# Sparse stage of a two-layer decoder step: scores in two sets of banks from pair 19 on, and the first exponential ahead of the scaling

## Chip, cores and metric

The kernel runs on one core of one Trainium2 chip. The metric is the device time of one execution in microseconds (us).

## What is computed

Two decoder layers run for a prompt of 512 tokens and for 8 sample sequences of one new token each, over a paged cache of 1024 earlier tokens. Each layer adds three groups of heads (stick-breaking attention, retention, native sparse attention) and then a squared-ReLU feed-forward part. The change lies in the sparse attention. Cut to that part, for one block of 128 queries:

```python
s = einsum('btgrd,bngd->btgrn', qg, kcmp) * scale          # branch 0: compressed keys
p = where(vmask, softmax(where(vmask, s, NEG)), 0.0)
o_cmp = einsum('btgrn,bngd->btgrd', p, vcmp)
...
s2 = where(m2, einsum('btgrd,btgnjd->btgrnj', qg, kg) * scale, NEG)
o_slc = einsum('btgrnj,btgnjd->btgrd', softmax(s2), vg)    # branch 1: selected keys
...
p = softmax(where(m, einsum('btgrd,bsgd->btgrs', qg, k) / sqrt(HEAD_DIM), NEG))
o = einsum('btgrs,bsgd->btgrd', p, v)                      # branch 2: window
...
o_nsa = sum(o_nsa3 * n_g[..., None], axis=-2)              # gated sum of the branches
```

There are 8 query heads in 2 groups, so a group has 4 heads (r = 0 to 3). In the kernel the gate is multiplied into the factor by which the exponentials are scaled.

## The kernel before

A layer has four stages, each a block in which every engine runs its own list of instructions in order, with waits on semaphores between the lists: projections, stick-breaking attention with retention, sparse attention, and the output projection with the feed-forward part (here "the mixing stage"). A loop runs them twice.

In the sparse stage two programs share the engines: `prompt_sparse`, and `sample_cached` for the 8 sample sequences. `in_turn` weaves their steps together: one step of each in turn for 34 turns, and from then on (VALUES_FROM) two prompt steps to one sample step.

**Pairs.** The prompt's work is a list of 36 units, called pairs here: `pairs[u]` is a query tile qt, a branch br and a head r within the group, and it handles that head in both groups (g = 0 and 1). The query tiles come in the order 3, 2, 1, 0, with 9 pairs each: one for the compressed branch (all 8 heads at once), then four for the selected and four for the window branch. A pair reads (qt + 1) * 128 keys, so its rows are 512 wide for pairs 0 to 8, 384 for 9 to 17, 256 for 18 to 26 and 128 for 27 to 35. Pairs 18 and 27 are compressed ones.

**The steps of a pair.** For pair u, in the names and lines of the code:

- `scores(pe, u)` (TensorE, L1350 the mask, L1354 the products) writes the scores of g = 0 and 1 to the PSUM banks `bank(u, 0)` and `bank(u, 1)`, which are banks 0 and 1 for every pair. So it first waits until both exponentials of pair u - 1 have read them (`exp_done` at 2 * u).
- `largest(u)` (VectorE, L1510) reduces each row of a bank to its maximum.
- `exp(u, 0)` and `exp(u, 1)` (ScalarE, L1422) read a bank and write the exponentials to `prob`, with row sums.
- `norm(u)` (VectorE, L1494 and L1495) makes gate over sum from both row sums.
- `scale(u, 0)` and `scale(u, 1)` (ScalarE, L1432) multiply the rows by that.
- `turn(pe, u, 0)` and `turn(pe, u, 1)` (TensorE, L1369) transpose the scaled rows into banks 2 and 3.
- `copy(u, 0)` and `copy(u, 1)` (ScalarE, L1449, L1453 or L1454) take them to SBUF.
- `values(pe, u)` (TensorE, L1390, L1383 for the compressed branch) multiplies by the values into bank 5, once for two heads. At the end of a query tile ScalarE takes bank 5 out (L1473).

**The order around the change** is written by hand in three loops over u. TensorE: scores(u), turn(u-1, 0), turn(u-1, 1), values(u-2), then a step of the sample program. ScalarE: scale(u-1, 0), scale(u-1, 1), exp(u, 0), copy(u-1, 0), exp(u, 1), copy(u-1, 1). VectorE: norm(u-1), largest(u). Each list is worked off in order.

From turn 34 on, which is pair 17, the sample program has on TensorE only the products with the gathered values left: 16 steps (L1715, L1718), one behind each of the pairs 16 to 31 or so, and then one last step that picks rows (L1728, L1731) through bank 6. Bank 7 and bank 6 serve earlier sample steps, bank 4 their sums.

Of the kernel before, what the change touches and what calls it, by code (L numbers as in the profile page):

```python
# [14 lines left out]
P = 128  # L15
# [44 lines left out]
N_FIRST = CONST_AT["neg_suffix"][0]  # L60
SEMS_EVEN, SEMS_ODD = 80, 50
VALUES_FROM = 34
CMP_BUFS = 4


# [64 lines left out]
class Decoder:  # L130
# [1171 lines left out]
    def prompt_sparse(self):  # L1302
# [4 lines left out]
        qk_done, nmax_ready, exp_done, w_ready, normed, turned, copied = (  # L1307
            self.sem(s) for s in ("ns_qk", "ns_negmax", "ns_exp", "ns_weight", "ns_normed", "ns_turned", "ns_copied"))
# [13 lines left out]
        U = len(pairs)  # L1322
        group, ends = [], []
        for qt, br, r in pairs:
            group.append(len(ends))
            if r in (None, 1, 3):
                ends.append(len(group) - 1)
        bank = lambda u, g: self.ps[:, g, :]
        turn_bank = lambda g: self.ps[:, 2 + g, :]
        slot = lambda u, g: (2 * u + g) % 4  # L1330

# [1 line left out]

        def scores(pe, u):
            qt, br, r = pairs[u]
            if u >= 1:
                pe.wait_ge(exp_done, 2 * u)
            if br == 0:
                s = bank(u, 0)
                mask = self.cmp_neg_b[:, qt * 16:qt * 16 + 16].unsqueeze(1).broadcast_to([P, 8, 16])  # L1340
                pe.matmul(s[:, 0:P], self.ident_b[:], mask, start=True, stop=True, skip_group_check=True)
                for q in range(4):
                    ins = pe.matmul(s[:, 0:P].rearrange("p (g r n) -> p r g n", g=2, r=4)[:, q],
                                    self.tt[:, T_NQ + q, qt * P:(qt + 1) * P], self.k_diag, start=False,
                                    stop=True, skip_group_check=True)
                ins.then_inc(qk_done, 2)
                return
            nk = (qt + 1) * P
            for g in range(2):
                pe.matmul(bank(u, g)[:, nk - P:nk], self.ident_b[:], self.nsa_neg_b[:], start=True, stop=True,  # L1350
                          skip_group_check=True)
            for g in range(2):
                p = slice(g * HD, (g + 1) * HD)
                pe.matmul(bank(u, g)[:, 0:nk], self.tt[p, T_NQ + r, qt * P:(qt + 1) * P],  # L1354
                          self.tt[p, (T_SK, T_WK)[br - 1], 0:nk], start=False, stop=True, skip_group_check=True
                          ).then_inc(qk_done, 1)
# [51 lines left out]
        def act_steps(act):  # L1408
            def exp(u, g):
                qt, br, r = pairs[u]  # L1410
                if br == 0 and g == 1:
                    return
                nk = (qt + 1) * P
                k = 2 * u + g
                act.wait_ge(nmax_ready, k + (2 if br == 0 else 1))
                if k >= 4:
                    act.wait_ge(turned, k - 3)
                pr = prob[slot(u, g)]
                if br == 0:
                    act.activation(pr[:, 0:P], pr[:, 0:P], ACT.Exp).then_inc(exp_done, 2)  # L1420
                else:
                    act.activation(pr[:, 0:nk], bank(u, g)[:, 0:nk], ACT.Exp, bias=nmax[slot(u, g)],  # L1422
                                   accum_out=rsum[:, slot(u, g):slot(u, g) + 1]).then_inc(exp_done, 1)

            def scale(w, g):
                qt, br, r = pairs[w]
                if br == 0:
                    return
                k = slot(w, g)
                pr = prob[k][:, 0:(qt + 1) * P]  # L1430
                act.wait_ge(w_ready, w + 1)
                act.activation(pr, pr, ACT.Copy, scale=rcp[:, k:k + 1]).then_inc(normed, 1)  # L1432

            def copy(w, g):
                qt, br, r = pairs[w]
                if br == 0 and g == 1:
                    return
                n = group[w]
                act.wait_ge(turned, 2 * w + (2 if br == 0 else g + 1))
                if n >= 2:  # L1440
                    act.wait_ge(pv_done, n - 1)
                if br == 0:
                    act.activation(ptc[n % 2], turn_bank(0)[:, 0:P], ACT.Copy).then_inc(copied, 2)
                    return
                cols_of = slice((r % 2) * P, (r % 2 + 1) * P)
                nb, dst = qt + 1, pt[n % 2][g]
                src = turn_bank(g)[:, 0:nb * P]
                if nb in (2, 4):
                    ins = act.activation(dst[:, 0:nb // 2, :, cols_of], src.rearrange("p (t b x) -> p t b x", b=2, x=P),  # L1449
                                         ACT.Copy)  # L1450
                else:
                    if nb == 3:
                        act.activation(dst[:, 0, :, cols_of], src[:, 0:2 * P].rearrange("p (b x) -> p b x", b=2), ACT.Copy)  # L1453
                    ins = act.activation(dst[:, nb // 2, 0, cols_of], src[:, (nb - 1) * P:nb * P], ACT.Copy)  # L1454
                ins.then_inc(copied, 1)

            for u in range(U + 3):
                if 1 <= u <= U:
                    scale(u - 1, 0)
                    scale(u - 1, 1)  # L1460
                if u < U:
                    exp(u, 0)
                yield
                if 1 <= u <= U:
                    copy(u - 1, 0)
                if u < U:
                    exp(u, 1)
                if 1 <= u <= U:
                    copy(u - 1, 1)
                if u >= 3 and (u == U + 2 or pairs[u - 2][1] == 0):  # L1470
                    qt = pairs[u - 3][0]
                    act.wait_ge(pv_done, 5 * (turns.index(qt) + 1))
                    act.activation(self.xtv[:, 4:8, cols(qt)], self.ps[:, 5, :].rearrange("p (r q) -> p r q", r=4), ACT.Copy  # L1473
                                   ).then_inc(o_read, 1)
                yield
# [47 lines left out]
    def sample_cached(self):  # L1523
# [57 lines left out]
        o_kept = unused[:, 2048:2560]  # L1581
# [30 lines left out]
        U = len(units)  # L1612
# [5 lines left out]
        def pe_steps(pe):  # L1618
            for u in range(U + 1):
                if u < U:  # L1620
# [4 lines left out]
                    for j, piece in enumerate(pieces):  # L1625
                        ins = pe.transpose(self.ps[:, 7, j * P:(j + 1) * P], piece, ident)
# [3 lines left out]
                if u >= 1:  # L1630
# [4 lines left out]
                    for c in range(2):  # L1635
                        ins = pe.matmul(self.ps[c * R:(c + 1) * R, bank, at:at + 256], q_slc[:, b, :],
                                        kt[w % 2][:, c * 256:(c + 1) * 256], start=(b == 0 and at == 0),
                                        stop=(b == NB - 1), skip_group_check=True)
# [6 lines left out]
            for j, blk in enumerate((T_SK, T_WK)):  # L1645
                ins = pe.matmul(self.ps[0:R, 6, 256 + 8 * j:264 + 8 * j], q64, self.tt[:, blk, SEQ:TOK], start=True,
                                stop=True, skip_group_check=True)
# [11 lines left out]
            for i in range(7, -1, -1):  # L1659
                row = lsb[:, i * 32:(i + 1) * 32].unsqueeze(1)  # L1660
                ins = pe.matmul(cum[:, 0:(i + 1) * 32], self.c("neg_suffix"), row.broadcast_to([P, i + 1, 32]),
                                start=(i == 7), stop=True, skip_group_check=True)
                if i < 7:
                    ins = pe.matmul(cum[:, (i + 1) * 32:256], self.c("neg_later"), row.broadcast_to([P, 7 - i, 32]),
                                    start=False, stop=True, skip_group_check=True)
# [4 lines left out]
            for i in range(8):  # L1670
                ins = pe.transpose(self.ps[:, 7, i * R:(i + 1) * R], pslc[:, i * P:(i + 1) * P], ident[0:R, 0:R])
# [8 lines left out]
            for j, dg in enumerate((d_slc, d_win)):  # L1680
                ins = pe.matmul(self.ps[0:NB, 7, 384 + j * R:384 + (j + 1) * R], self.c("seq_ind")[0:R], dg,
                                start=True, stop=True, skip_group_check=True)
# [8 lines left out]
            for f in range(2):  # L1691
                for k, v0 in enumerate((S_V, W_V)):
                    pe.matmul(out_nsa(0, f), p_new[:, k * R + f * 32:k * R + (f + 1) * 32], pj[0:NB, 4, v0:v0 + P],
                              start=False, stop=False, skip_group_check=True)
            self.wait_item(pe, IT_VW)
            w = self.slot(IT_VW)
            for b in range(NB):
                for j in range(4):
                    ins = pe.matmul(out_nsa(j, b // 4), nsa_own(win_pad, 4, b, j),
                                    w[:, (b * 4 + j) * P:(b * 4 + j + 1) * P], start=False, stop=False,  # L1700
                                    skip_group_check=True)
# [23 lines left out]

            pe.wait_ge(kept, 1)
            for x in range(2):
                pe.matmul(self.ps[:, 6, 8 * x:8 * x + 8], o_kept[:, x * P:(x + 1) * P], self.c("pick_seq"), start=True,  # L1728
                          stop=True, skip_group_check=True)
            for f in range(2):  # L1730
                ins = pe.matmul(self.ps[:, 6, 16 + 16 * f:32 + 16 * f], o_kept[:, 256 + f * P:256 + (f + 1) * P],  # L1731
                                self.c("pick_head"), start=True, stop=True, skip_group_check=True)
            ins.then_inc(picked, 1)
            yield
# [24 lines left out]
        def dve_steps(dve):  # L1759
# [109 lines left out]
            yield  # L1869
            yield  # L1870
            dve.wait_ge(picked, 1)
            dve.tensor_copy(self.o_sample, self.ps[:, 6, 0:48])
            yield

        def act_steps(act):
# [523 lines left out]
```

## Time and profile before

| what | us |
|---|---|
| median of 3 runs | 1884.0 (1882.71 to 1889.55) |
| the profiled execution, its own time | 1879.55 |
| its span, first to last instruction | 1877.8 |

The rows below are from the profiled execution, so sums are made against 1879.55 us, of which 1.75 us lie outside the span. The sparse stage of the first layer takes some 180 us of the span (from about 303 us on), that of the second begins some 922 us later; the pairs that the change touches are worked on from about 431 us and 1352.5 us. In a row of instructions the bracket is the idle time of the engine just before, and what ended it. A busy TensorE says little on how near it is to its peak.

### The profile page before, as it was taken

Reading aid. Unit: us, or ns where it says so; the run is one execution under the profiler, and the core shown is the slowest. Engines: PE = TensorE matmul, PEld = TensorE weight load, DVE = VectorE, ACT = ScalarE, POOL = GpSimd, SP = SyncE. Lnnn points to the kernel's source line nnn. Section 1 sums busy time; section 2 is a strip of 40 time slices with the busy share of each in tenths; the row PEclk is TensorE's granted clock in tenths of the full one; section 3 lists DMA queues with packets and bytes.
Section 4 is the critical chain, followed back from the end, with each engine's and each line's share of the span. In section 5 each row is a group of like instructions: output and inputs, shape, how many; then the busy total and the mean of one; then the engine's idle time right before and its main releaser. Section 6 shows DMA issues by size and latency. Waiting matters only on the chain. (4 is left out here: it accounts for less than half of the span.)

```text
span 1877.8 us, 24981 instructions
## 1 busy us (share of the span) xinstructions
PE 1728.2 (92%) x9202; PEld 1384.3 (74%) x9202; DVE 897.5 (48%) x1721; ACT 517.3 (28%) x1309; POOL 550.8 (29%) x750
## 2 busy tenths in 40 slices
PE   6999877788889999999989998787889899999998
PEld 5888754445678888888878887444548788888887
DVE  4258355863554434343324655568435543444433
ACT  2121344456422201111111223355562211111102
POOL 0466201622122222222307461036112222121223
PEclk7999977989899999999999998798899999999999
DMA  6641041537322222222256214036371222222223
GB/s 215 232 173 46 1 126 71 183 117 246 92 90 90 90 84 72 73 87 90 90 170 218 90 41 106 21 124 236 112 236 46 78 73 75 89 90 90 90 90 136
DMA packets 107961, 210.25 MB, mean 112 GB/s; under 512 B 28160, under 2 KB 37168, under 8 KB 103360
## 3 DMA queue, kind: packets, MB, share of 16 engines
q1 hardware_dynamic: 92976, 141.52, 22.3%
q0 software_dynamic: 13824, 67.12, 10.2%
q8 instruction: 76, 1.25, 0.3%
q14 instruction: 45, 0.37, 0.1%
q10 hardware_dynamic: 1040, 0.00, 0.0%
HBM read 199.93 MB, written 17.06 MB: 116 GB/s over the span
## 5 line engine op out<-in xcount | busy, mean ns | idle before, releaser
L550 PE MATMUL ps<-xt,ring 128*128 128x260 f32 x1536 | 349.4, 386 | 8.8 <-DVE xt L709 8.8
L550 PEld LDWEIGHTS ps<-xt,ring 128*128 128x128 f32 x1536 | 291.0, 192 | 54.2 <-issue 9.9
L2207 ACT ACTIVATE tt<-ps 128x260 f32<-128x260 f32 x108 | 41.8, 387 | 354.9 <-PE ps L2103 236.2
L2207 ACT ACTIVATE scr<-ps 128x260 f32<-128x260 f32 x108 | 41.8, 387 | 354.7 <-PE ps L2103 228.1
L644 ACT ACTIVATE tt<-ps 128x520 f32<-128x520 f32 x48 | 29.0, 603 | 313.7 <-PE ps L550 313.7
L729 DVE TENSOR_REDUCE big<-tt 128x128 f32<-128x1024 f32 x32 | 61.5, 1945 | 108.0 <-POOL tt L790 56.6
L1510 DVE TENSOR_REDUCE small<-ps 128x1 f32<-128x512 f32 (+3 forms) x128 | 56.8, 486 | 89.5 <-PE ps L1354 89.5
L2149 POOL TENSOR_TENSOR x_fm<-x_fm,scr 128x260 f32<-128x260 f32 x60 | 50.7, 845 | 157.8 <-DVE scr L2362 54.2
L2149 POOL TENSOR_TENSOR x_fm<-x_fm,tt 128x260 f32<-128x260 f32 x58 | 47.9, 826 | 164.4 <-DVE tt L2362 71.2
L1369 PEld LDWEIGHTS ps<-cst,xt 128*128 128x128 f32 x328 | 39.1, 153 | 73.9 <-ACT xt L1432 46.5
L2049 PE MATMUL ps<-big,ring 128*128 128x260 f32 x384 | 92.3, 382 | 0.0
L2039 PE MATMUL ps<-big,ring 128*128 128x260 f32 x384 | 92.3, 382 | 0.0
L2069 PE MATMUL ps<-big,ring 128*128 128x260 f32 x384 | 92.0, 382 | 0.0
L1369 PE MATMUL ps<-cst,xt 128*128 128x128 f32 x328 | 65.4, 314 | 28.5 <-ACT xt L1432 19.2
L1422 ACT ACTIVATE xt<-ps,small 128x512 f32<-128x512 f32 (+3 forms) x128 | 67.4, 526 | 69.7 <-DVE small L1510 68.9
L2069 PEld LDWEIGHTS ps<-big,ring 128*128 128x128 f32 x384 | 73.0, 190 | 11.2
L2039 PEld LDWEIGHTS ps<-big,ring 128*128 128x128 f32 x384 | 73.0, 190 | 11.2
L2049 PEld LDWEIGHTS ps<-big,ring 128*128 128x128 f32 x384 | 72.9, 190 | 11.3
L1432 ACT ACTIVATE xt<-xt,small 128x512 f32<-128x512 f32 (+3 forms) x128 | 64.9, 557 | 33.4 <-DVE small L1495 33.4
L1922 POOL TENSOR_TENSOR tt<-ring,tt 128x1024 f32<-128x1024 f32 (+1 forms) x32 | 58.0, 1819 | 52.1 <-DVE scr L1756 38.3
L286 POOL DMA_INDIRECT ring<-in_cache_sb_k,row_i x16 | 15.7, 979 | 150.7 <-POOLq L900 136.7
L2175 POOL TENSOR_TENSOR big<-big 128x260 f32<-128x260 f32 x16 | 11.8, 736 | 161.6 <-ACT big L2212 161.6
(431 smaller groups left out, 3564.6 us busy)
## 6 DMA issues: line engine op xcount, KB each, us to landing
ring<-in_w_up SPq DMA_DIRECT2D x16, 2048.0 KB, 8.3
ring<-in_w_down SPq DMA_DIRECT2D x16, 2048.0 KB, 7.8
ring<-in_w_in SPq DMA_DIRECT2D x15, 2048.0 KB, 10.6
ring<-in_state_win_k SPq DMA_DIRECT2D x2, 2048.0 KB, 8.3
ring<-in_state_win_v SPq DMA_DIRECT2D x2, 2048.0 KB, 10.1
ring<-in_w_out SPq DMA_DIRECT2D x4, 1024.0 KB, 6.2
ring<-in_w_out SPq DMA_DIRECT2D x8, 512.0 KB, 9.0
out_s_win_k<-in_state_win_k SPq DMA_DIRECT2D x2, 2044.0 KB
```

The lines of the kernel that those rows point to most:

```text
L550: ins = pe.matmul(self.ps[:, 2 * (u % 2) + half, 0:H], w[:, k, f * P:(f + 1) * P], self.xtv[:, k, half * H:(half + 1) * H], start=(k == 0) ...
L729: dve.tensor_reduce(c_sum[i % 2], self.cmp_buffer(i).rearrange("p (i n) -> p n i", i=8), AXX, ALU.add).then_inc(c_summed, 1)
L1369: ins = pe.transpose(turn_bank(g)[:, b * P:(b + 1) * P], prob[slot(w, g)][:, b * P:(b + 1) * P], self.c("ident"))
L1422: act.activation(pr[:, 0:nk], bank(u, g)[:, 0:nk], ACT.Exp, bias=nmax[slot(u, g)], accum_out=rsum[:, slot(u, g):slot(u, g) + 1]).then_inc( ...
L1432: act.activation(pr, pr, ACT.Copy, scale=rcp[:, k:k + 1]).then_inc(normed, 1)
L1510: dve.tensor_reduce(nmax[slot(u, g)], bank(u, g)[:, 0:(qt + 1) * P], AXX, ALU.max, negate=True).then_inc(nmax_ready, 1)
L1922: pool.tensor_tensor(prod[half][:, 0:n * 256].rearrange("p (i n) -> p i n", i=n), self.slot(IT_K + b)[:, half * 1024:half * 1024 + n * 256 ...
L2039: ins = pe.matmul(bank(u, 0), w[:, lo(k), 0, :], mv[:, lo(k), h0], start=(k == 0), stop=True, skip_group_check=True)
L2049: ins = pe.matmul(bank(u, 1), w[:, hi(k), 0, :], mv[:, hi(k), h0], start=(k == 0), stop=True, skip_group_check=True)
L2069: ins = pe.matmul(bank(u, 0), w[:, hi(k), 1, :], tv[:, 3, k, :], start=False, stop=True, skip_group_check=True)
L2149: pool.tensor_tensor(x, x, t, ALU.add).then_inc(done, 1)
L2207: act.activation(tmp(u, j), bank(u, 0), ACT.Copy).then_inc(done, 1)
```

## The change

It has three parts, which all begin with pair 19 (PAIRED_FROM):

- Odd pairs write their scores to banks 6 and 7, even pairs to 0 and 1. `scores(u)` therefore waits for the exponentials of pair u - 2 and not of pair u - 1.
- On ScalarE `exp(u, 0)` stands ahead of `scale(u-1, 0)` and `scale(u-1, 1)`.
- The last step of the sample program uses bank 4 in place of bank 6.

No instruction is added or removed.

```diff
+PAIRED_FROM = 19
...
-        bank = lambda u, g: self.ps[:, g, :]
+        bank = lambda u, g: self.ps[:, g + (6 if u >= PAIRED_FROM and u % 2 else 0), :]
...
         def scores(pe, u):
             qt, br, r = pairs[u]
-            if u >= 1:
+            if u >= PAIRED_FROM:
+                pe.wait_ge(exp_done, 2 * (u - 1))
+            elif u >= 1:
                 pe.wait_ge(exp_done, 2 * u)
...
             for u in range(U + 3):
+                if PAIRED_FROM <= u < U:
+                    exp(u, 0)
                 if 1 <= u <= U:
                     scale(u - 1, 0)
                     scale(u - 1, 1)
-                if u < U:
+                if u < PAIRED_FROM:
                     exp(u, 0)
                 yield
...
-                pe.matmul(self.ps[:, 6, 8 * x:8 * x + 8], o_kept[:, x * P:(x + 1) * P], self.c("pick_seq"), start=True,
+                pe.matmul(self.ps[:, 4, 8 * x:8 * x + 8], o_kept[:, x * P:(x + 1) * P], self.c("pick_seq"), start=True,
...
-                ins = pe.matmul(self.ps[:, 6, 16 + 16 * f:32 + 16 * f], o_kept[:, 256 + f * P:256 + (f + 1) * P],
+                ins = pe.matmul(self.ps[:, 4, 16 + 16 * f:32 + 16 * f], o_kept[:, 256 + f * P:256 + (f + 1) * P],
...
-            dve.tensor_copy(self.o_sample, self.ps[:, 6, 0:48])
+            dve.tensor_copy(self.o_sample, self.ps[:, 4, 0:48])
```

On ScalarE, among the 256-wide pairs, the list before reads as follows. L1432 is scale, L1422 exp, L1449 copy; xt holds `prob`, big the copies, ps the banks.

```order
L1432 ACTIVATE xt<-xt,small 128x256 x2
L1422 ACTIVATE xt,small<-ps,small 128x256
L1449 ACTIVATE big<-ps 128x2x128
L1422 ACTIVATE xt,small<-ps,small 128x256
L1449 ACTIVATE big<-ps 128x2x128
L1432 ACTIVATE xt<-xt,small 128x256 x2
L1422 ACTIVATE xt,small<-ps,small 128x256
```

In the list of the changed kernel at the same place, lines stand 3 further down (L1435 scale, L1425 exp, L1452 copy).

```order
L1425 ACTIVATE xt,small<-ps,small 128x256
L1435 ACTIVATE xt<-xt,small 128x256 x2
L1452 ACTIVATE big<-ps 128x2x128
L1425 ACTIVATE xt,small<-ps,small 128x256
L1452 ACTIVATE big<-ps 128x2x128
L1425 ACTIVATE xt,small<-ps,small 128x256
L1435 ACTIVATE xt<-xt,small 128x256 x2
```

The two scalings of a pair stood ahead of the next pair's first exponential, and stand behind it now; the rest keeps its order.

On TensorE at the same pairs the list of the changed kernel is this (even2 is the semaphore `exp_done`, even4 counts the scaled rows, even6 the copies; L1353 and L1357 are scores, L1372 turn, L1720 and L1723 the sample step).

```order
L1353 MATMUL ps<-nsa_neg_b,ident_b 128x128 [waits even2]
L1353 MATMUL ps<-nsa_neg_b,ident_b 128x128
L1357 MATMUL ps<-tt 128x256 x2
L1372 MATMUL ps<-cst,xt 128x128 [waits even6,even4]
L1372 MATMUL ps<-cst,xt 128x128
L1372 MATMUL ps<-cst,xt 128x128 [waits even6,even4]
L1372 MATMUL ps<-cst,xt 128x128
L1720 MATMUL ps<-ring,tt 32x256 [waits slot1_slc_gathered,slot1_sb_gathered]
L1720 MATMUL ps<-ring,tt 32x256 x3
L1723 MATMUL ps<-ring,tt 32x128 x4
```

Nothing has moved on TensorE: before, the same rows stand in the same order. What has changed there is the number that the wait on even2 asks for, and the banks.

## Rows read from the trace of the kernel before

**Rows 1.** Head of the page: the span.

```profile
span 1877.8 us, 24981 instructions
```

**Rows 2.** Busy time by stretch; then granted clock (of 1.0), DMA share, GB/s.

```profile
303.00:431.00 128.00, 105.94 (x737) 61.92 (x739) 82.53 (x165) 67.02 (x172) 55.98 (x49) 0.88 0.43 153
431.00:462.00 31.00, 27.26 (x278) 15.02 (x274) 10.22 (x40) 20.64 (x67) 7.49 (x8) 0.94 0.67 239
438.00:441.00 3.00, 3.00 (x26) 1.57 (x14) 0.61 (x2) 0.15 (x1) 0.00 (x0) 0.50 0.54 209
1352.50:1383.50 31.00, 27.26 (x278) 15.01 (x274) 10.26 (x41) 20.64 (x67) 7.49 (x8) 0.94 0.67 240
...
```

**Rows 3.** Timeline, pairs 22 to 24: start, length (us), engine, line, [idle before <-releaser].

```profile
...
443.60 0.47 ACT L1422 ACTIVATE xt<-ps,small 128x256 f32<-128x256 f32 x1
...
443.90 1.08 PE L1390 MATMUL ps<-big 128*64 128x256 f32 x8
...
444.91 0.64 PE L1715 MATMUL ps<-ring,tt 128*32 128x256 f32 x8
...
445.70 0.29 PE L1350 MATMUL ps<-nsa_neg_b,ident_b 128*128 128x128 bf16 x2
...
446.55 0.66 PE L1369 MATMUL ps<-cst,xt 128*128 128x128 f32 x4
446.65 0.76 DVE L1510 TENSOR_REDUCE small<-ps 128x1 f32<-128x256 f32 x2 [1.36 <-PE ps L1354]
447.11 0.47 ACT L1422 ACTIVATE xt<-ps,small 128x256 f32<-128x256 f32 x1 [0.87 <-DVE small L1510]
...
447.13 0.64 PE L1715 MATMUL ps<-ring,tt 128*32 128x256 f32 x8
...
447.57 0.37 ACT L1449 ACTIVATE big<-ps 128x256 f32<-128x256 f32 x1
...
447.84 0.47 ACT L1422 ACTIVATE xt<-ps,small 128x256 f32<-128x256 f32 x1
...
448.43 0.17 DVE L1494 RECIPROCAL small<-small 128x2 f32<-128x2 f32 x1 [1.03 <-ACT xt L1422]
...
448.46 0.28 PE L1350 MATMUL ps<-nsa_neg_b,ident_b 128*128 128x128 bf16 x2 [0.47 <-ACT xt L1422]
...
448.83 0.91 ACT L1432 ACTIVATE xt<-xt,small 128x256 f32<-128x256 f32 x2 [0.15 <-DVE small L1495]
...
449.79 0.20 PEld L1369 LDWEIGHTS ps<-cst,xt 128*128 128x128 f32 x2 [0.20 <-ACT xt L1432]
449.87 0.48 ACT L1422 ACTIVATE xt<-ps,small 128x256 f32<-128x256 f32 x1
...
```

**Rows 4.** Timeline of a sample step and of pair 21, in the stretch from 438 to 441 us.

```profile
...
437.63 0.82 PE L1715 MATMUL ps<-ring,tt 128*32 128x256 f32 x8
...
438.81 0.40 PE L1350 MATMUL ps<-nsa_neg_b,ident_b 128*128 128x128 bf16 x2
...
440.39 0.76 DVE L1510 TENSOR_REDUCE small<-ps 128x1 f32<-128x256 f32 x2 [4.33 <-PE ps L1354]
...
```

**Rows 5.** Timeline of the 128-wide pairs, 30 to 32.

```profile
...
469.67 0.37 ACT L1422 ACTIVATE xt<-ps,small 128x128 f32<-128x128 f32 x1 [2.48 <-DVE small L1510]
...
470.69 0.29 PE L1350 MATMUL ps<-nsa_neg_b,ident_b 128*128 128x128 bf16 x2 [0.23 <-ACT xt L1422]
...
471.07 0.69 ACT L1432 ACTIVATE xt<-xt,small 128x128 f32<-128x128 f32 x2 [0.26 <-DVE small L1495]
471.43 0.49 DVE L1510 TENSOR_REDUCE small<-ps 128x1 f32<-128x128 f32 x2 [0.40 <-PE ps L1354]
...
471.76 0.37 ACT L1422 ACTIVATE xt<-ps,small 128x128 f32<-128x128 f32 x1
471.81 0.14 PEld L1369 LDWEIGHTS ps<-cst,xt 128*128 128x128 f32 x1 [0.15 <-ACT xt L1432]
...
474.51 0.37 ACT L1422 ACTIVATE xt<-ps,small 128x128 f32<-128x128 f32 x1 [0.66 <-DVE small L1510]
...
```

## The prediction

> **What bounds the stretch now.** I read the head of the page for the span [rows 1], then the busy time by stretch to see how full the engines are where the change acts, then the timeline there, instruction by instruction, because the question is which wait ends last in each pair.
>
> The stretches show TensorE busy for 27.26 of the 31.00 us in which the 256-wide pairs run, ScalarE for 20.64 and VectorE for 10.22, and both layers alike to a hundredth [rows 2], so what is worked out for one layer counts twice. The timeline shows how one pair releases the next [rows 3]. From exp(22, 0) to exp(23, 0) it takes 447.11 - 443.60 = 3.51 us, from exp(23, 0) to exp(24, 0) 449.87 - 447.11 = 2.76 us. The two differ in what holds the scores up:
>
> - Ahead of scores(23) TensorE has values(20), from 443.90, and a sample step, from 444.91. The scores start at 445.70 with no idle time: TensorE itself is late.
> - Ahead of scores(24) there is only the sample step from 447.13. A sample step takes 445.70 - 444.91 = 0.79 us, so TensorE is through at about 447.92, and the scores start at 448.46 after 0.47 us of idle time that ScalarE's L1422 ended. That is the wait on `exp_done`, the one that the change takes away.
>
> Meanwhile scale(23) starts at 448.83, ahead of exp(24, 0) at 449.87: it runs while TensorE writes scores and VectorE looks for maxima. Its time costs nothing now, because this work covers it.
>
> **The change, part by part.**
>
> *The banks.* Scores(u) may go ahead of exp(u-1, 1). The wait removed is 0.47 us in a pair such as 24, and nothing in one such as 23. But the maxima of pair u still stand behind norm(u-1) on VectorE, which starts 448.43 - 447.84 = 0.59 us after exp(u-1, 1) does. Alone, this part is worth at most 0.47 us in half the pairs.
>
> *The exponential ahead of the scaling.* The list of TensorE is unchanged, and in it turn(u-1) stands behind scores(u) and ahead of scores(u+1). turn(u-1) needs scale(u-1), which now stands behind exp(u, 0), which needs the maximum of scores(u). So there is a closed ring with all of one pair in it: scores(u), maximum, exp(u, 0), both scalings, the second transposes, perhaps values, the sample step, scores(u+1). Before, the scaling waited for norm(u-1) alone and ran beside the scores and maxima of the next pair. The cover is gone, and what is late next is the sample step and scores(u+1), which queue behind the transposes.
>
> The ring for a 256-wide pair, from [rows 3]:
>
> - exp to the next instruction on ScalarE, 447.11 to 447.57: 0.46
> - start of the scalings to the second half of the transposes, 448.83 to 449.79: 0.96
> - that half, of the four from 446.55 to 447.13: 0.29
> - sample step: 0.79
> - start of scores to the maximum, 445.70 to 446.65: 0.95
> - maximum to exp, 446.65 to 447.11: 0.46
>
> Sum 3.91 us against 2.76: +1.15. With values (443.90 to 444.91: 1.01) it is 4.92 against 3.51: +1.41.
>
> For 128 wide [rows 5]: exp and its sum take some 0.10 less (0.37 against 0.47 for the instruction), so 0.36; scaling to second transposes 471.07 to 471.81, 0.74; the half transposes some 0.18 (an estimate, from half the columns); sample step 0.79; scores to maximum 470.69 to 471.43, 0.74; maximum to exp 0.33. Sum 3.14, against 471.76 - 469.67 = 2.09 without values now; with values it is 474.51 - 471.76 = 2.75 now. I take +1.05 for both, values adding about as much before as after.
>
> Per layer, the steps from one first exponential to the next: 19 to 20 and 28 to 29 follow a compressed pair, which has no scalings: 0. Five wide ones without values (20, 21, 23, 25, 27 as the first of the two): 5 x 1.15 = 5.75. Three with (22, 24, 26): 3 x 1.41 = 4.23. Four narrow ones (29, 30, 31, 33): 4 x 1.05 = 4.20. Two narrow ones without a sample step (32, 34): 3.14 - 0.79 - 2.09 = 0.26 each, 0.52. Sum 14.7 us a layer, 29.4 us for both. Nothing behind can take it back: the next stage begins when this one's last pair is through.
>
> *Bank 4 in place of bank 6* moves no instruction and adds no wait: the sums in bank 4 have been read when that step starts. It would cost something only if that read were late, which the step waits for in either kernel. No gain can come of it: 0. No transfer is issued otherwise; the gathers for the sample steps are asked for by the steps themselves, and with slower pairs they have more time.
>
> *The clock.* In the new ring TensorE stands idle from the end of the scores (0.85 us, 445.70 to 446.55) through maximum, exp and the first scaling. Scores to second transposes is 0.95 + 0.46 + 0.46 + 0.96 = 2.83, less 0.85 for the scores and 0.29 for the first half: about 1.7 us of 3.9 idle, 57% busy, where 88% are busy now. The granted clock is 0.94 in that stretch, and 0.88 in the one before it, which is busy for 105.94 of 128 us, 83% [rows 2]; between the levels 1.0 (2.4 GHz) and 0.5 (1.2 GHz) a mean of 0.88 is 24% of the time at the lower one. What that costs a pair is seen where the clock is 0.50, from 438 to 441 us [rows 2]: sample step 437.63 to 438.81, 1.18 in place of 0.79; scores to maximum 438.81 to 440.39, 1.58 in place of 0.95 [rows 4]. That is +1.02, up to +2.0 where values (at most doubled) come in; 1.5 on average. Bounds for the 28 longer steps of both layers: none hit, 0; all hit, 42 us. Being emptier than the stretch with 24% at the lower clock, I take 30%: 28 x 1.5 x 0.3 = 13 us.
>
> Sum: 1879.55 + 29.4 + 13 = 1922 us for the profiled execution. It lies 4.45 us below the median of the runs shown, so against that median 1926 us.
>
> *A rule that speaks for the change.* The wait of 0.47 us ahead of scores(24) is there in every pair that has no values [rows 3]. The Trainium skill, in Perfetto Trace Analysis, section Optimizing Tensor Performance, says that independent matmul groups should rotate through different PSUM banks, so that reading one out overlaps the next group's matmuls. By that rule this change would pay; it is the rule of the fourth case below. The trace agrees that such a wait exists, but what comes between two groups of scores here, the transposes that need the scaling, is not independent of them.
>
> **The rivals.**
>
> 1. *Forecast: the ring, with the lower clock in some pairs.* 1926 us, 0.58.
> 2. *The ring at full clock throughout.* 1884 + 29.4 = 1913 us. For it: in the stretch now the clock is 0.94, with TensorE waiting in every second pair. Against it: the 24% above. 0.20.
> 3. *The ring, with the lower clock in most pairs.* 1884 + 29.4 + 42 = 1955 us. For it: 57% busy is far less than any stretch in rows 2. Against it: at the lower clock TensorE's own work takes longer, so its busy share rises again. 0.14.
> 4. *Faster: the exponentials set the pace.* If TensorE had room enough that late transposes delayed nothing, the loop would be exp(u-1, 1), norm, maxima, exp(u, 0): 0.59 (447.84 to 448.43), at most 0.40 for norm (448.43 to 448.83), 0.46, together 1.45 where now it is 449.87 - 447.84 = 2.03. That is 0.58 less in at most 32 steps of both layers, 19 us: 1865 us. The place is the wait ahead of scores such as scores(24). The second transposes now start 449.79 - 447.84 = 1.95 after exp(u-1, 1); they would start 1.45 + 0.46 + 0.96 = 2.87 after it, 0.92 later. TensorE's room there is 448.46 - 447.92 = 0.54. Above 0.92 this case would hold; it does not. The rule of the Trainium skill quoted above leads here. 0.04.
> 5. *Nothing changes.* If scores(u) were never waited for and the scalings were ready before TensorE got to the transposes, both edits would be covered: 1884 us. The pairs with values come near it on the first count, but the scalings now start after the maximum, so not on the second. 0.04.
>
> **How the numbers follow.** The predicted time is that of case 1, 1926 us. Case 2 at 1913 belongs in the range, with 5 us below for steps that overlap more than I think; case 3 lies outside, and its lower part, with 0.6 of the steps at the lower clock, is 1884 + 29.4 + 25 = 1938; halfway on to 1955 is 1947, where I end: 1908 to 1947. A measurement of this kernel tells about 0.5% (9.4 us) from no change. Slower by more: cases 1 to 3, 0.92. Within: case 5, 0.04. Faster by more: case 4, 0.04.
>
> **What would show it.** In the profile of the changed kernel, the timeline of pairs 21 to 26 should have TensorE's transposes waiting for the scalings in every pair, over 1 us each time; scores should start straight behind the sample step, never behind an exponential; ScalarE should run exp, scale, scale, then stand idle for the transposes before a copy. First exponentials should lie 3.9 and 4.9 us apart in turn, more where the granted clock reads 0.5. If they lie 2.8 and 3.5 apart, or the idle time of the transposes stays at 0.4, the ring is not the bound and I am wrong. If the stretch's clock stays at 0.94, case 2 holds.

## The result and the profile after

| kernel | median us (lowest to highest) | ratio to before, 95% interval |
|---|---|---|
| before, runs beside it | 1884.8 (1882.71 to 1889.55), 4 runs | |
| changed | 1947.53 (1938.37 to 1949.69), 4 runs | 1.032, 1.0281 to 1.0358 |

The change makes the kernel 3.2% slower. The median lies 21.5 us above the forecast of 1926 us and 0.5 us above the top of its range; taken as a ratio to the 1884.0 us from which the forecast was made, 1.032 gives 1944 us, 3 us below that top. The profiled execution took 1946.89 us. Its span is 67.3 us longer than that in [rows 1], as the head of the page and the clock in 40 slices show:

```profile
span 1945.1 us, 24981 instructions
PE 1768.8 (91%) x9202; PEld 1403.4 (72%) x9202; DVE 897.3 (46%) x1721; ACT 518.8 (27%) x1309; POOL 551.6 (28%) x750
PEclk8999978886799999999999997798867999999999
```

Before, the same two lines were these:

```profile
PE 1728.2 (92%) x9202; PEld 1384.3 (74%) x9202; DVE 897.5 (48%) x1721; ACT 517.3 (28%) x1309; POOL 550.8 (29%) x750
PEclk7999977989899999999999998798899999999999
```

Instructions are as many as before. TensorE is busy for 40.6 us more although it has the same work, which suggests that part of that work ran at a lower clock.

Where the time went is read from one event that every pair has, the start of exp(u, 0), as the prediction did. From exp(19, 0) to exp(35, 0) it took 50.53 us in the first layer before and 50.50 in the second, 101.0 in all (the two rows of before for the first layer are further down). After, it took 80.80 and 81.60, 162.4 in all. So 61.4 of the 67.3 us lie between these two events. First the busy time of the two halves of that stretch (19 to 27 and 27 to 35) in both layers, then in the first layer the single steps from exp(19, 0) to exp(26, 0). The columns are the stretch, its length, the busy time of PE, PEld, DVE, ACT and POOL with instructions, then the granted clock, the DMA share and GB/s:

```profile
431.11:477.91 46.80, 34.10 (x251) 16.73 (x247) 8.77 (x33) 19.00 (x62) 7.49 (x8) 0.71 0.44 157
477.91:511.91 34.00, 24.66 (x177) 13.91 (x177) 7.84 (x37) 14.46 (x59) 0.00 (x0) 0.72 0.65 186
1386.80:1430.71 43.91, 31.20 (x251) 15.62 (x247) 8.79 (x33) 19.00 (x62) 7.49 (x8) 0.81 0.48 168
1430.71:1468.40 37.69, 28.45 (x177) 15.60 (x177) 7.93 (x37) 14.46 (x60) 0.00 (x0) 0.55 0.60 169
...
431.11:434.46 3.35, 2.86 (x34) 1.38 (x30) 1.08 (x5) 1.19 (x6) 0.94 (x1) 1.00 0.77 308
434.46:442.45 7.99, 5.11 (x34) 3.04 (x34) 1.07 (x5) 2.96 (x9) 0.94 (x1) 0.79 0.57 198
442.45:446.43 3.98, 2.48 (x26) 1.24 (x26) 1.08 (x5) 2.48 (x8) 0.94 (x1) 1.00 0.02 4
446.43:453.00 6.57, 5.06 (x34) 2.20 (x34) 1.09 (x5) 2.48 (x9) 0.93 (x1) 0.74 0.68 239
453.00:458.04 5.04, 3.54 (x26) 1.56 (x26) 1.08 (x5) 2.48 (x9) 1.38 (x2) 0.70 0.04 10
458.04:465.48 7.44, 5.94 (x34) 2.61 (x34) 1.07 (x5) 2.47 (x8) 0.49 (x1) 0.50 0.56 205
465.48:471.02 5.54, 4.04 (x26) 1.83 (x26) 1.08 (x5) 2.48 (x8) 1.36 (x2) 0.50 0.05 7
```

Two things are to be seen. The step from pair 21 to pair 22 ran at full clock and took 3.98 us: this is the ring of the prediction, 3.91, where it was 2.76 [rows 3]. The step from 25 to 26 is the same work at a clock of 0.50 and took 5.54. So there are two losses, one on top of the other, and the stretches read 0.55 to 0.81 where [rows 2] reads 0.94.

The timeline from exp(21, 0) on shows the ring itself (start, duration, engine, line, tiles; the bracket is idle time and what ended it). After, L1425 is exp, L1435 scale, L1372 the transposes, L1452 the copy, L1720 and L1723 the sample step, L1353 and L1357 the scores, L1515 the maxima:

```profile
442.45 0.47 ACT L1425 ACTIVATE xt<-ps,small 128x256 f32<-128x256 f32 x1 [4.91 <-DVE small L1515]
442.92 0.90 ACT L1435 ACTIVATE xt<-xt,small 128x256 f32<-128x256 f32 x2
443.47 0.84 PE L1372 MATMUL ps<-cst,xt 128*128 128x128 f32 x4 [1.51 <-ACT xt L1435]
443.94 0.38 ACT L1452 ACTIVATE big<-ps 128x256 f32<-128x256 f32 x1
444.23 0.64 PE L1720 MATMUL ps<-ring,tt 128*32 128x256 f32 x8
445.02 0.29 PE L1353 MATMUL ps<-nsa_neg_b,ident_b 128*128 128x128 bf16 x2
445.97 0.76 DVE L1515 TENSOR_REDUCE small<-ps 128x1 f32<-128x256 f32 x2 [0.80 <-PE ps L1357]
446.43 0.47 ACT L1425 ACTIVATE xt<-ps,small 128x256 f32<-128x256 f32 x1 [1.38 <-DVE small L1515]
```

The transposes waited 1.51 us for the scalings, which stand behind the exponential. Sample step and scores(22) are queued behind them and start one straight after the other; the scores wait for no exponential any more (no bracket at 445.02). The maximum and the next exponential wait for those scores, and the ring is closed. The table of waits, from 431 to 514 us (total, times, longest), sums it up:

```profile
ACT xt L1425 <- DVE small L1515: 41.0, 16, 4.9
PEld ps L1372 <- ACT xt L1435: 27.3, 24, 2.2
PE ps L1372 <- ACT xt L1435: 20.3, 15, 1.6
```

Before, from 431 to 486 us, the first was 12.9 us, and for scalings the matmuls of the transposes (PE) waited 0.8 us, once, and their weight loads (PEld) 5.6 us; the same table of the kernel before (L1422 exp, L1510 maxima, L1369 transposes, L1432 scale):

```profile
ACT xt L1422 <- DVE small L1510: 12.9, 10, 3.6
PEld ps L1369 <- ACT xt L1432: 5.6, 16, 1.3
PE ps L1369 <- ACT xt L1432: 0.8, 1, 0.8
```

### The profile page after: what moved, and what is told of

It reads as the page before. It is cut to its first block and busy times, and to the rows that moved or that the text cites. A ratio compares the mean times of both kernels' runs of the same rounds, so it can differ in the third digit from the quotient of the medians.

```text
span 1945.1 us, 24981 instructions
## 1 busy us (share of the span) xinstructions
PE 1768.8 (91%) x9202; PEld 1403.4 (72%) x9202; DVE 897.3 (46%) x1721; ACT 518.8 (27%) x1309; POOL 551.6 (28%) x750
## 5 line engine op out<-in xcount | busy, mean ns | idle before, releaser
L1372 PE MATMUL ps<-cst,xt 128*128 128x128 f32 x328 | 71.3, 333 | 65.5 <-ACT xt L1435 58.4
L1372 PEld LDWEIGHTS ps<-cst,xt 128*128 128x128 f32 x328 | 40.8, 157 | 117.1 <-ACT xt L1435 91.7
L1515 DVE TENSOR_REDUCE small<-ps 128x1 f32<-128x512 f32 (+3 forms) x128 | 56.8, 485 | 121.6 <-PE ps L1357 121.5
L1425 ACT ACTIVATE xt<-ps,small 128x512 f32<-128x512 f32 (+3 forms) x128 | 67.2, 525 | 127.1 <-DVE small L1515 126.9
L1435 ACT ACTIVATE xt<-xt,small 128x512 f32<-128x512 f32 (+3 forms) x128 | 64.5, 553 | 27.3 <-DVE small L1500 27.2
L1393 PE MATMUL ps<-big 128*64 128x256 f32 x320 | 60.4, 525 | 0.7 <-ACT big L1457 0.7
L1357 PE MATMUL ps<-tt 64*128 64x512 f32 (+3 forms) x256 | 61.0, 560 | 0.0
```

The costliest lines, as they stand in the source:

```text
L1372: ins = pe.transpose(turn_bank(g)[:, b * P:(b + 1) * P], prob[slot(w, g)][:, b * P:(b + 1) * P], self.c("ident"))
L1393: ins = pe.matmul(self.ps[g * HD:(g + 1) * HD, 5, rp * 256:(rp + 1) * 256], pj[:, b, v0:v0 + HD], pt[n % 2][g][:, b // 2, b % 2, :], start ...
```

## The experiments

The theory: moving the exponential ahead of the scalings closes the ring, the second set of banks neither helps nor harms, and what the ring doesn't explain is the lower clock of a TensorE that the ring leaves partly idle. The rivals: that the banks have a part in the loss; that the clock has none, so that more work on TensorE can only cost; that the exponential ahead of the scaling costs wherever the scores stand; and that, once the scores stand elsewhere, its place doesn't matter. Four of the kernels (the banks only, the exponential first only, the three or two products, the scores earlier with the exponential first) were measured beside one set of runs of the kernel before (median 1884.7 us, 19 runs), the other three beside another (1886.03 us, 11 runs).

| kernel | median us (lowest to highest) | ratio to before, 95% interval | pairs 19 to 35, us, layers 1 and 2 |
|---|---|---|---|
| banks only | 1883.03 (1878.94 to 1886.43) | 0.9996, 0.9981 to 1.0011 | 50.57, 50.63 |
| exponential first only | 1944.09 (1943.47 to 1944.87) | 1.0314, 1.0283 to 1.0346 | 82.21, 74.68 |
| changed, with products to fill the gap | 1923.99 (1922.63 to 1924.21) | 1.0209, 1.0178 to 1.024 | 64.57, 64.57 |
| changed, with one such product | 1926.77 (1925.23 to 1927.24) | 1.0223, 1.0194 to 1.0252 | 68.04, 68.02 |
| changed, scores earlier | 1879.94 (1879.13 to 1883.41) | 0.998, 0.9965 to 0.9995 | 46.64, 46.72 |
| scores earlier, scaling first | 1866.76 (1864.63 to 1871.23) | 0.9905, 0.9882 to 0.9928 | 42.74, 42.71 |
| the same, values last | 1866.72 (1862.9 to 1868.31) | 0.9902, 0.988 to 0.9924 | 42.16, 42.13 |

The last column doesn't carry over whole to the kernel's time: outside these pairs the profiled executions are 0.4 to 14.8 us longer than that of the kernel before. What lies there is taken up with the filled gap and under "The rest".

### The banks alone

The changed kernel with ScalarE's list as before:

```diff
             for u in range(U + 3):
-                if PAIRED_FROM <= u < U:
-                    exp(u, 0)
                 if 1 <= u <= U:
                     scale(u - 1, 0)
                     scale(u - 1, 1)
-                if u < PAIRED_FROM:
+                if u < U:
                     exp(u, 0)
```

> The change without its second part: banks and the looser wait, but scalings ahead of the first exponential as before. Theory 1 (the ring that the order on ScalarE closes): no ring, so about the time of the kernel before, 1880 to 1888 us; scores start without waiting for an exponential, and the first exponentials stay 2.5 to 3.7 us apart. Rival A (the other banks or the looser wait cost the time): 1920 us or more. Rival B (rotating banks alone pays, 0.47 us in half the pairs): about 1876 us.

Measured: 1883.03 us, ratio 0.9996 (0.9981 to 1.0011), no difference. The timeline shows where the 0.47 us of [rows 3] went (L1718 and L1721 are the sample step here, L1393 the values):

```profile
448.28 0.47 ACT L1425 ACTIVATE xt<-ps,small 128x256 f32<-128x256 f32 x1
448.37 0.29 PE L1353 MATMUL ps<-nsa_neg_b,ident_b 128*128 128x128 bf16 x2
449.27 0.91 ACT L1435 ACTIVATE xt<-xt,small 128x256 f32<-128x256 f32 x2 [0.15 <-DVE small L1498]
449.83 0.84 PE L1372 MATMUL ps<-cst,xt 128*128 128x128 f32 x4 [0.55 <-ACT xt L1435]
450.60 1.08 PE L1393 MATMUL ps<-big 128*64 128x256 f32 x8
```

The scores start without waiting, but the transposes behind them wait 0.55 us for the scaling, which stands behind exp(u, 1) and the norm as before. Values and the next sample step start that much later. So the step without values took 2.54 us and the one with values 3.72, together 6.26, against 2.76 + 3.51 = 6.27 in [rows 3]: the wait has moved by one place in TensorE's list.

### The exponential first alone

The kernel before with this as its only edit:

```diff
             for u in range(U + 3):
+                if PAIRED_FROM <= u < U:
+                    exp(u, 0)
                 if 1 <= u <= U:
                     scale(u - 1, 0)
                     scale(u - 1, 1)
-                if u < U:
+                if u < PAIRED_FROM:
                     exp(u, 0)
```

> The kernel before with the order on ScalarE alone changed from pair 19 on, banks and waits as before. Theory 1: the ring is closed by the order alone, so the whole loss is here: 1940 to 1955 us, plain wide pairs 3.9 to 4.0 us apart at full clock. Rival A (banks): 1884 us. Rival C (the loss needs both parts together): between, 1895 to 1930 us.

Measured: 1944.09 us, ratio 1.0314 (1.0283 to 1.0346), the loss of the whole change. The banks have no part in it that shows. Busy time by stretch, pairs 19 to 27 of the first and of the second layer:

```profile
434.12:480.91 46.79, 34.09 (x251) 16.74 (x247) 8.78 (x33) 18.97 (x63) 7.49 (x8) 0.71 0.45 158
1389.74:1432.24 42.50, 29.79 (x251) 15.08 (x247) 8.79 (x33) 18.98 (x63) 7.49 (x8) 0.84 0.49 173
```

Both layers issue the same instructions, yet they differ by 4.29 us here, and by 7.5 us up to pair 35. The clock is another, 0.71 and 0.84, and TensorE's busy time differs by 4.30 us, as much as the stretch; VectorE, ScalarE and GpSimd are busy alike to 0.01 us. That separates the part of the loss that is fixed by the program's order from one that isn't.

### Products that fill the gap

To the changed kernel, products are added on TensorE between the scores and the transposes, which nobody reads: three for a 256-wide pair and two for a 128-wide one, about as long as the gap, and none behind a compressed pair. They wait for what has long been copied, so that they start without a wait of their own:

```diff
                     scores(pe, u)
+                if PAIRED_FROM < u < U and pairs[u - 1][1] > 0:
+                    pe.wait_ge(copied, 2 * u - 3)
+                    for _ in range(3 if pairs[u][0] == 1 else 2):
+                        pe.matmul(turn_bank(0)[:, 256:512], self.c("ident"), self.tt[:, T_NQ, 0:256], start=True, stop=True,
+                                  skip_group_check=True)
                 if 1 <= u <= U:
```

> The changed kernel with three (wide pairs) or two (narrow) extra products of 256 columns, whose result nobody reads, between scores(u) and the first transposes, where TensorE otherwise waits: it adds work that the outputs do not need. Theory 1 with the clock: of the 63 us lost, 29 are the ring and the rest, some 33, the lower clock; the extra work fills the wait, so the granted clock in the stretch goes from about 0.75 to above 0.9 and the time falls to 1905 to 1925 us. Rival D (the rest is a longer ring, not the clock): the time stays at 1947 us or grows with the added work, 1947 to 1990 us.

Measured: 1923.99 us, ratio 1.0209 (1.0178 to 1.024): with 148 more matmul instructions the kernel is 23.5 us faster than the changed one (the kernels before beside the two took 1884.7 and 1884.8 us). Busy time of the two halves of the stretch, first layer, and the timeline of one ring with values, L1405 being the added products, L1430 exp:

```profile
432.73:469.98 37.25, 35.78 (x297) 21.02 (x293) 8.78 (x33) 19.00 (x63) 7.51 (x8) 1.00 0.55 198
469.98:497.30 27.32, 24.85 (x205) 14.91 (x204) 7.75 (x37) 14.46 (x60) 0.00 (x0) 1.00 0.83 233
```

```profile
446.55 0.47 ACT L1430 ACTIVATE xt<-ps,small 128x256 f32<-128x256 f32 x1 [1.38 <-DVE small L1520]
447.57 0.84 PE L1372 MATMUL ps<-cst,xt 128*128 128x128 f32 x4
448.34 1.08 PE L1393 MATMUL ps<-big 128*64 128x256 f32 x8
450.99 1.56 PE L1405 MATMUL ps<-tt,cst 128*128 128x256 f32 x6
451.55 0.47 ACT L1430 ACTIVATE xt<-ps,small 128x256 f32<-128x256 f32 x1 [2.39 <-DVE small L1520]
```

The clock is 1.00 throughout. The transposes start 1.02 us behind the exponential, as in the timeline after the change (443.47 - 442.45), with no idle time of PE in front of them now. Steps without values take 3.98 us and those with values 5.00 (451.55 - 446.55), and the stretch takes 64.57 us in each layer, 129.1 in all. That is the ring alone: 129.1 - 101.0 = 28.1 us. The changed kernel needs 162.4, so 33.3 us more, on the same order with fewer products: this is the lower clock, and the rival by which more work could only cost falls. A part of this run's time lies elsewhere: its span is 42.9 us longer than before, 14.8 more than the ring, and those lie ahead of pair 19 (1.7), between pair 35 and pair 19 of the next layer (6.3), and behind the last (6.8), where, but for the last scalings, the program has no edit. Some 5 us of them are lost in the mixing stages, 2.5 and 2.6 us, where the clock is lower than before: in the second ten microseconds behind the stretch it reads 0.81, 0.95 before, and in the 40 us that begin 40 us behind it 0.91, 0.96 before (first layer). How that comes about isn't settled, nor is all of the rest.

### One such product

The same with one product in each gap:

```diff
-                    for _ in range(3 if pairs[u][0] == 1 else 2):
+                    for _ in range(1):
```

> The changed kernel with one extra product of 256 columns a pair in TensorE's wait, where an earlier run had three or two (1924 us); its result is not read. Theory with the clock: less of the wait is filled, so the clock holds in part of the stretch: granted clock between 0.75 and 1.0 and a time between 1924 and 1947 us. Rival D (the extra work helps in another way than by the clock): the clock stays near 0.75 while the time falls.

Measured: 1926.77 us, ratio 1.0223 (1.0194 to 1.0252). Busy time of the two halves, first layer:

```profile
432.20:470.96 38.76, 30.98 (x267) 16.18 (x263) 8.78 (x33) 18.98 (x62) 7.48 (x8) 0.96 0.54 190
470.96:500.24 29.28, 24.43 (x190) 13.77 (x191) 7.83 (x37) 14.44 (x59) 0.00 (x0) 0.89 0.78 217
```

The steps between full tiles are again 3.98 and 5.00 us; what is longer than with more products are two steps at the beginning of a tile (8.00 for 6.49 and 7.01 for 5.50) and the last (2.86 for 2.42). 68.04 + 68.02 = 136.1 us: one product of 256 columns in each gap gives back 26.3 of the 33.3 us. Outside the pairs this run too is longer than before, by 10.7 us.

### The scores earlier

If the ring is what costs, it should become shorter by taking out of it what needn't be in it. In the changed kernel scores(u + 1) are put straight behind the transposes of pair u - 1, ahead of values(u - 2) and of the sample step; the looser wait of the second set of banks allows that:

```diff
             for u in range(U + 2):
-                if u < U:
+                if u <= PAIRED_FROM:
                     scores(pe, u)
...
                     turn(pe, u - 1, 1)
+                if PAIRED_FROM <= u < U - 1:
+                    scores(pe, u + 1)
                 if u >= 2:
```

> The changed kernel with scores(u+1) moved on TensorE to stand straight behind turn(u-1), ahead of values and the sample step, from pair 19 on; ScalarE keeps the first exponential ahead of the scalings. Theory 1: values and sample step leave the ring and run while VectorE and ScalarE work on the next pair; the worked-out loops give about the time of the kernel before, 1880 to 1895 us, first exponentials some 3.3 us apart in the wide pairs. Rival E (the exponential ahead of the scaling costs by itself, on ScalarE, whatever TensorE does): 1930 us or more.

Measured: 1879.94 us, ratio 0.998 (0.9965 to 0.9995). The loss is gone with the exponential still ahead of the scalings, so that order costs the 3% only with the scores where they were. In the timeline L1427 is exp, L1437 scale:

```profile
447.33 0.47 ACT L1427 ACTIVATE xt<-ps,small 128x256 f32<-128x256 f32 x1 [0.49 <-DVE small L1517]
448.35 0.84 PE L1372 MATMUL ps<-cst,xt 128*128 128x128 f32 x4 [0.90 <-ACT xt L1437]
449.02 0.28 PE L1353 MATMUL ps<-nsa_neg_b,ident_b 128*128 128x128 bf16 x2
450.42 0.47 ACT L1427 ACTIVATE xt<-ps,small 128x256 f32<-128x256 f32 x1 [0.49 <-DVE small L1517]
```

The transposes still wait, 0.90 us, and 450.42 - 447.33 = 3.09 us is the prediction's ring without its sample step, 3.91 - 0.79 = 3.12. Sample step and values run in the gap, and the clock of pairs 19 to 27 is 1.00. Two steady steps are still 3.09 + 3.32 = 6.41, more than the 6.27 before; most of the gain over before lies in the steps 19 to 22, at a tile's beginning, 9.11 us against 12.58. In both layers the pairs take 7.7 us less than before (93.4 and 101.0), but the span of the profiled execution, 1877.4 us, is 0.4 us less than before: 7.3 us are lost again outside the pairs.

### Scores earlier, and the scaling first again

The same order on TensorE, with ScalarE's list as in the kernel before (the edit shown under the banks alone).

> Banks and looser wait of the change, scores(u+1) straight behind turn(u-1) on TensorE from pair 19 on, scalings ahead of the first exponential as before. Theory 1: rotating banks pays once the scores stand where the looser wait lets them start early, and the scaling runs beside them: by the loops some 5 us a layer less than before, 1873 to 1880 us, and 2 to 6 us less than with the first exponential ahead (1880 us). Rival F (the order on ScalarE is indifferent once TensorE's is mended): 1880 us, as with the exponential ahead.

Measured: 1866.76 us, ratio 0.9905 (0.9882 to 0.9928), faster than both kernels and by more than was expected of it. In the timeline L1437 is scale, L1427 exp, L1393 the values:

```profile
446.95 0.91 ACT L1437 ACTIVATE xt<-xt,small 128x256 f32<-128x256 f32 x2 [0.15 <-DVE small L1500]
447.51 0.84 PE L1372 MATMUL ps<-cst,xt 128*128 128x128 f32 x4
447.77 0.45 ACT L1427 ACTIVATE xt<-ps,small 128x256 f32<-128x256 f32 x1
448.19 0.28 PE L1353 MATMUL ps<-nsa_neg_b,ident_b 128*128 128x128 bf16 x2
449.03 1.08 PE L1393 MATMUL ps<-big 128*64 128x256 f32 x8
449.47 0.91 ACT L1437 ACTIVATE xt<-xt,small 128x256 f32<-128x256 f32 x2 [0.16 <-DVE small L1500]
450.28 0.46 ACT L1427 ACTIVATE xt<-ps,small 128x256 f32<-128x256 f32 x1
```

TensorE no longer stands in front of any of these, and ScalarE passes from scale to exp without a gap. From 446.95 to 449.47 ScalarE is idle for the 0.16 us of the last bracket alone, so in this step its own list has become the limit. A step without values is 450.28 - 447.77 = 2.51 us, one with values 3.11, together 5.62 against 6.27. From pair 19 to 35 it is 42.74 us, 3.9 less than with the exponential first: the scaling belongs in front, and its place does matter.

### The values last

The same with values(u - 3) at the beginning of the next step, behind the sample step:

```diff
                 if u <= PAIRED_FROM:
                     scores(pe, u)
+                else:
+                    values(pe, u - 3)
...
-                if u >= 2:
+                if 2 <= u < PAIRED_FROM:
                     values(pe, u - 2)
                 yield
+            values(pe, U - 1)
```

> As the kernel of the run before, with values(u-2) moved behind the sample step as well, so that TensorE's list is transposes, scores of the next pair, sample step, values. Theory 1: another 1.5 us a layer less, 1870 to 1878 us. Rival F: no difference beyond 0.2%, 1876 to 1882 us.

Measured: 1866.72 us, ratio 0.9902 (0.988 to 0.9924), the same as without it. Inside the stretch 0.6 us a layer are gained: two steps at the beginning of a tile are 0.94 us shorter (2.94 instead of 3.88, 2.62 instead of 3.56), the last one is 1.3 longer.

## Why the prediction was right or wrong

**The direction and its mechanism were right.** The exponential ahead of the scaling alone gives the loss (1.0314), the banks alone nothing (0.9996). The waits are where they were foreseen: transposes for scalings, 1.51 us in the pair shown and 1.16 to 1.55 in all 15 of them from 431 to 514 us, scores straight behind the sample step, ScalarE for the maximum. One sign did not come: ScalarE was to stand idle for the transposes before a copy. In the pair shown it doesn't (the scalings end at 443.82, the copy starts at 443.94), and from 431 to 514 us it does so 7 times, 2.2 us in all.

**The ring's term was right.** Forecast 29.4 us in both layers, measured 28.1 at full clock. By steps: 3.98 without values for 3.91, 5.00 with them for 4.92; the narrow pairs, with a price taken from a subtraction and an estimate, took 3.21 for 3.14. By the same steps it is partly luck that the sums agree. The step from pair 20 to pair 21 was counted at 1.15 us and costs nothing (6.49 us against 6.48 before in the first layer): TensorE waits there for ScalarE to take bank 5 out, ahead of the compressed branch's values, 2.10 us before and 1.38 with filled gaps, which the prediction left out. That from 28 to 29 is 0.27 us shorter than before instead of equal, and that from 29 to 30 costs 0.82 for 1.05. Against these, that from 27 to 28 costs 1.48 for 1.15, and most others came out 0.06 to 0.09 us dearer than worked out.

**The banks were worth 0, as far as the sum goes.** "At most 0.47 us in half the pairs" was the bound, and the reading under it was off: in the first layer before, scores from pair 19 on wait for an exponential five times, 0.23 to 1.02 us (ahead of pairs 24, 26, 31, 33 and 35), not in every pair without values. The runs show that the transposes take over that wait (0.55 us in the pair shown). Bank 4 for bank 6 wasn't tried by itself; the kernel with the banks alone has it and is no slower, and the fastest kernels have it.

**The step that failed is the clock's share: "Being emptier than the stretch with 24% at the lower clock, I take 30%".** The term was 13 us and measured 33.3 (162.4 - 129.1). Its other factor held: set against the steps of the kernel with filled gaps, 24 of the 32 steps of both layers are over 0.1 us longer, 11 in the first and 13 in the second, by 1.39 us on average where I had 1.5. The number of such steps was wrong, three in four instead of 8.4 of 28. In time, between the levels 1.0 and 0.5, the mean of 0.71 in the first layer is 58% at the lower one, and that of 0.69 in the second (0.81 and 0.55, weighted by length) 62%. The bounds I had put down, 0 and 42 us, hold it; I chose near the lower one because the only row from which I took a share was that of a fuller stretch. The kernel before itself warns against reading it from the busy share: its pairs 19 to 27 and 27 to 35 were

```profile
431.02:460.12 29.10, 26.02 (x263) 14.31 (x263) 8.80 (x33) 19.79 (x65) 7.49 (x8) 0.94 0.68 242
460.12:481.55 21.43, 16.39 (x174) 9.50 (x162) 7.85 (x37) 13.87 (x59) 0.00 (x0) 1.00 0.94 267
```

so 89% busy at 0.94 and 76% busy at 1.00, while one product in each gap makes 83% busy at 0.89.

**The rest.** 67.3 - 61.4 = 5.9 us of the span lie outside pairs 19 to 35, of which 3.9 between the layers and 2.0 at the end. I had put nothing there. 1.9 of them are the ring's end: from exp(35, 0) to the first transposes of the mixing stage it takes 5.12 us before and 6.08 after, in each layer, for the scalings of pair 34 now stand behind that exponential. The other kernels bear this out: 5.1 us where the scaling is first, 6.1 where the exponential is, 5.7 and 5.8 with three or two products in the gaps. Then the mixing stage, laid beside that of before product by product, falls back by 2.9 us in the first layer and 2.4 in the second, in two places where its products take up to twice as long: the clock reads 0.76 and 0.80 in the second ten microseconds behind exp(35, 0), 0.95 before, and 0.91 in the 40 us that begin 40 us behind it, 0.96 before. That is the lower clock again, outside the pairs; why it falls there stays open. 1.4 us come back behind the last product, and stretches that no edit touches differ by 1 to 3 us between runs. Ring 28.1, clock in the pairs 33.3 and the rest 5.9 make up the 67.3 us.

**The rivals.** The ring at full clock throughout is what filled gaps make of it; unfilled, the clock falls. The lower clock in most pairs, case 3 with its 0.14, is what happened (24 of 32 steps): the result lies 21.5 us above case 1 and 7.5 below case 3. That it lies at the edge of the range and not far outside comes from the half of the way to case 3 that the range took in. Case 5, no change, falls with the 3.2%. Case 4, and with it the rule of the Trainium skill (Perfetto Trace Analysis, section Optimizing Tensor Performance) that independent groups should rotate through banks, needed scores that are free to run ahead. The runs don't bear it out by itself: rotation alone gave 0.9996, rotation with the scores ahead of the values and the sample step 0.9905. What the earlier scores would give without the second set of banks wasn't tried, so how much of the 0.9905 the banks bring isn't shown.

## What to carry to other kernels

Before moving an instruction on an in-order engine, write down the whole loop that the new order closes across engines, with everything that queues behind each waiting instruction: here 3.91 us was read from the old trace and 3.98 measured. Before adding a second buffer, look whether the program's order lets its producer start early; here the banks were worth nothing by themselves, and together with scores moved ahead of work that they don't need the kernel gained 1%, of which the banks' own share wasn't measured. When a change empties TensorE, carry the clock's loss in the range up to its full bound, since here its share couldn't be read from the busy share of another stretch.

## What the runs showed of the hardware

Work that nobody reads made the kernel faster: 148 added matmul instructions took it from 1947.53 to 1923.99 us, by holding the granted clock at 1.00 where it had read 0.55 to 0.81; 60 gave 1926.77. And the same instructions in the same order, in the two layers of one execution, took 82.21 and 74.68 us at different clocks, so a term for the clock has a spread of several microseconds of its own. The four executions of the changed kernel show it too: the shortest, 1938.37 us, has the highest mean granted clock, 0.928, and the longest, 1949.69 us, the lowest, 0.918.
